# The forget gates' eight columns join the values' weights, and three rotating banks serve the projections beside attention

## The chip, the cores and the metric

The kernel is one program that runs on all 8 cores of a Trainium2 chip, one batch row on each core. The cores share nothing. The time is device microseconds of the slowest core. A core has TensorE (PE, matmuls into eight PSUM banks of 128 x 512 f32), VectorE (DVE), ScalarE (ACT), GpSimd (POOL) and DMA queues. Each engine runs its own instructions in the order in which they are written, and engines wait for each other with semaphores.

## What is computed

Two layers, each on a sequence of 2048 rows of width 1024. The part that matters is the combined projection and the forgetting attention:

```
h = rmsnorm(x, g_mix_pre) * (1.0 + scale_m[:, None]) + shift_m[:, None]
z = h @ w_in
q, k, v, fl, pu, ch, cb, cc, gl = jnp.split(z, cuts, axis=-1)   # 512, 512, 512, 8, 256, 256, 256, 256, 3072
log_f = jax.nn.log_sigmoid(fl + b_f); cum_f = jnp.cumsum(log_f, axis=1)     # 8 heads of 64
logits = q @ k^T * 64**-0.5 + cum_f[query] - cum_f[key]; causal mask; softmax; @ v
```

The rest of a layer is a pooling branch and a short convolution on `pu, ch, cb, cc`, gates `gl` that merge three branches, an output projection, and a squared-ReLU MLP of width 4096 with sandwich norms and a residual.

## The kernel before

The activations are kept transposed in four token tiles of 512 (`H[:, t, k, :]`, t = 0 to 3, eight chunks k of 128 features). Weights pass through a ring of three slots in SBUF. Each slot holds one tile of 8 x 512 columns, which POOL's DMA queue loads when the last group that reads the slot's former tile is done (`next_weights`).

**The projections q, k, v and f.** For each token tile there are four v units, one for each block of 128 tokens (`v_unit`, i = 0 to 3), four k units, one small unit for the running sum of the forget gates (`cum_unit`), and four q units (`qk_unit`). A unit is one accumulation group of eight matmuls (k = 0 to 7) into one PSUM bank. In a v unit the stationary operand is `H[:, t, k, i*128:(i+1)*128]` and 512 columns of weights stream past it. Beside each of these eight matmuls stands a second one with the same stationary operand and the 8 columns of the forget gates (L607), into another bank, `fbank`, which all four units of the tile share. So a token tile has 32 such pairs, and the two layers have 256.

**Where they run.** Tiles 0 and 1 are projected before attention, in a stretch of 24 units (`stretch`, units 198 to 221; for layer 1 this lies behind layer 0's MLP). The groups there rotate through banks 0 to 4, and bank 5 takes f and cum in turn. ScalarE and VectorE empty the banks between their own work on the norms of the next tiles, each in a fixed order: odd units on ACT (L953, L946, L972/L974), even ones on DVE (L1260, L1253, L1272/L1274). Tiles 2 and 3 are projected in between the steps of attention (`filling`), v, k, cum, q of tile 2 in part 0, those of tile 3 in part 1, and then 32 p2 units in part 2. These alternate between banks 5 and 6; bank 7 takes f, cum and the pool units. DVE empties all of them.

**Attention.** One step (g, h, j) handles 512 queries, one head and 128 keys: a logits matmul (L685, banks 0 to 2 in turn), exp on ACT (L991), a causal mask on POOL (L1682) for the diagonal blocks, and, four steps later, the product with the values (L700, bank 3 or 4 by the head's parity). A table `QUOTA` gives how many matmuls (pairs, in a v unit) of the filling go in after the logits of each step: 3 in each of the first 32 steps, about 1.5 in each of the next 64. `COST` gives a unit's size in that count, and `ENDS` the step behind which ACT and DVE handle a finished unit. During the first two query tiles DVE divides by the sums of two heads with one reciprocal of 3.35 us (L1338, `divide_pair`), which stands in DVE's order between the evictions. In the first eight steps ACT and DVE also modulate tile 3 (L939, L1224).

`turn` is the variable that all rotations share: `next_bank` and the picks of `filling` advance it, so the number of groups so far sets the bank with which the next stretch begins. After attention `gates` rotates through all eight banks.

Of the kernel before, what the change touches and what calls it, by code (L numbers as in the profile page):

```python
# [6 lines left out]
F32 = mybir.dt.float32  # L7
BF16 = mybir.dt.bfloat16
# [5 lines left out]
KD = 8  # L14
# [115 lines left out]
def qkv_items(t):  # L130
    return ([("v", t, i) for i in range(4)] + [("k", t, c) for c in range(4)] + [("cum", t)] +
            [("q", t, c) for c in range(4)])
# [13 lines left out]
COST = {"v": 8, "k": 8, "q": 8, "p2": 8, "cum": 1, "pool": 1}  # L146
# [120 lines left out]
TILES = 31  # L267


def tile_no(key):  # L270

    return {"v": 0, "k": 1, "q": 2, "p2": 3, "p4": 5, "p5": 13, "f2": 15, "f3": 23}[key[0]] + (
        key[-1] if len(key) > 2 else 0)
# [5 lines left out]
def build_nc():  # L279
# [9 lines left out]
    w_f_d = nc.dram_tensor("w_f", [DEPTH, 128, KD, 8], F32, kind="ExternalInput").ap()  # L289
# [6 lines left out]
    with ExitStack() as st:  # L296
# [10 lines left out]
        ring = sb("ring", [128, RING, 4096], BF16)  # L307
# [6 lines left out]
        wf_bf = sb("wf_bf", [128, KD, 8], BF16)  # L314
# [96 lines left out]
        def k8(s):  # L411
            return ring[:, s, :].rearrange("p (k n) -> p k n", k=KD)

        def k32(s):
            return ring[:, s, :].rearrange("p (k n) -> p k n", k=32)
# [10 lines left out]
        wf_in = Sig(sem("wf_in"))  # L426
# [42 lines left out]
            cons_in, c_in, wf_in, sc_ready, sqy_ready, sqx_ready, sqf_ready, sum_ready, rstd_ready, h_ready,  # L469
# [53 lines left out]
        def tensor_program(e):  # L523
# [65 lines left out]
            def v_unit(l, t, i, pick, fbank):  # L589

                if i == 0:
                    if t == 0:
                        e.wait_ge(wf_in.sem, wf_in[l])
# [5 lines left out]
                    open_bank(("f", l, t), fbank)  # L599
                s = ring_slot(("v", l))  # L600
                out, full = pick(("v", l, t, i))
                for k in range(KD):
                    lhs = H[:, t, k, i * 128:(i + 1) * 128]
                    mv = e.matmul(out[:], lhsT=lhs, rhs=k8(s)[:, k, :], start=k == 0, stop=k == KD - 1)  # L604
                    if k == KD - 1:
                        mv.then_inc(full, 1)
                    mf = e.matmul(ps[fbank][:, i * 8:(i + 1) * 8], lhsT=lhs, rhs=wf_bf[:, k, :],  # L607
                                  start=k == 0, stop=k == KD - 1)
                    if i == 3 and k == KD - 1:
                        mf.then_inc(banks.full[fbank], 1)  # L610
                    yield

            def cum_unit(l, t, fbank):

                out, full = open_bank(("cum", l, t), fbank)
# [37 lines left out]
            def filling(l):  # L653

                def pick(key):
# [1229 lines left out]
```

## Time and profile before

| | us |
|---|---|
| median of 3 runs | 2113.19 (2112.69 to 2113.33) |
| the profiled execution, its time | 2113.34 |
| its span (slowest core; the others 2108.3 to 2111.7) | 2111.7 |
| PE busy | 2023.8 (96%) |
| DVE / ACT / POOL busy | 1152.3 / 1042.9 / 248.9 |

About 1.6 us of the time lie around the span. The profile page gives busy times, what each group of instructions costs and what ended the idle time before it; the timeline gives single instructions with their start, their duration and, in brackets, the idle time before them and its releaser. A matmul of 512 columns is listed with 0.38 us, but the next one starts 0.216 us after it, as they are pipelined; what a matmul costs is read from starts. Layer 0 projects tiles 0 and 1 from 46 to 100 us and runs attention from 100 to 334 us; layer 1 does so from 1072 to 1120 us and from 1120 to 1354 us.

### The profile page before, as it was taken

Reading aid. Unit: us, or ns where it says so; the run is one execution under the profiler, and the core shown is the slowest. Engines: PE = TensorE matmul, PEld = TensorE weight load, DVE = VectorE, ACT = ScalarE, POOL = GpSimd, SP = SyncE. Lnnn points to the kernel's source line nnn. Section 1 sums busy time; section 2 is a strip of 40 time slices with the busy share of each in tenths; the row PEclk is TensorE's granted clock in tenths of the full one; section 3 lists DMA queues with packets and bytes.
Section 4 is the critical chain, followed back from the end, with each engine's and each line's share of the span. In section 5 each row is a group of like instructions: output and inputs, shape, how many; then the busy total and the mean of one; then the engine's idle time right before and its main releaser. Section 6 shows DMA issues by size and latency. Waiting matters only on the chain.

```text
span 2111.7 us, 31481 instructions; the slowest of 8 cores (2108.3 to 2111.8 us)
## 1 busy us (share of the span) xinstructions
PE 2023.8 (96%) x9856; PEld 930.8 (44%) x9856; DVE 1152.3 (55%) x1655; ACT 1042.9 (49%) x1791; POOL 248.9 (12%) x472
## 2 busy tenths in 40 slices
PE   2989999999999999999998999999999999999995
PEld 1444444444444444444444444444444444444442
DVE  1467866787578400851156786666747851154214
ACT  2789994222586311652147999722237652133211
POOL 5032241000000000000022223200000000000000
PEclk9999999999999999999999999999999999999998
DMA  9403005666366444574431301444534655558452
GB/s 176 128 2 61 14 9 88 101 102 100 100 140 151 72 77 80 114 188 78 80 81 41 61 2 21 66 78 73 94 101 108 120 112 80 80 109 195 76 80 80
DMA packets 27662, 185.84 MB, mean 88 GB/s; under 512 B 3952, under 2 KB 4080, under 8 KB 8944
## 3 DMA queue, kind: packets, MB, share of 16 engines
q0 software_dynamic: 19216, 130.13, 37.5%
q1 hardware_dynamic: 8288, 53.69, 7.5%
q8 instruction: 88, 1.44, 0.3%
q14 instruction: 70, 0.57, 0.1%
HBM read 282.47 MB, written 25.17 MB: 146 GB/s over the span
## 4 chain that ended last, share of the span: by engine, by line
PE 88%; DVE 4%; DMA 2%; issue 2%; ACT 2%; POOL 1%; DVEq 0%; ACTq 0%; another core or an unknown queue 0%; POOLq 0%
PE ps L765 21%; PE ps L776 21%; PE ps L724 15%; PE ps L685 5%; PE ps L739 5%; PE ps L700 5%; PE ps L638 5%; PE ps L754 4%; PE ps L628 3%; DMA X<-xT 2%; PE ps L604 2%; DVE xr L1338 1%; PE ps L549 1%; DVE X L1247 1%; PE ps L583 1%
## 5 line engine op out<-in xcount | busy, mean ns | idle before, releaser
L765 PE MATMUL ps<-H,ring 128*128 128x512 bf16 x2048 | 446.6, 379 | 0.0
L776 PE MATMUL ps<-M,ring 128*128 128x512 bf16 x2048 | 444.0, 379 | 0.0
L991 ACT ACTIVATE X<-ps,bias_sb 128x512 bf16<-128x512 f32 (+3 forms) x640 | 360.9, 631 | 27.2 <-PE ps L685 22.7
L724 PE MATMUL ps<-H,ring 128*128 128x512 bf16 x1536 | 362.8, 379 | 0.0
L765 PEld LDWEIGHTS ps<-H,ring 128*128 128x128 bf16 x2048 | 200.4, 98 | 241.6
L776 PEld LDWEIGHTS ps<-M,ring 128*128 128x128 bf16 x2048 | 200.4, 98 | 241.6
L1078 ACT ACTIVATE Y<-ps 128x512 f32<-128x512 f32 x192 | 114.0, 597 | 297.3 <-PE ps L724 297.2
L946 ACT ACTIVATE Y<-ps 128x512 f32<-128x512 f32 x100 | 59.4, 594 | 361.0 <-PE ps L776 361.0
L724 PEld LDWEIGHTS ps<-H,ring 128*128 128x128 bf16 x1536 | 150.1, 98 | 180.7
L700 PE MATMUL ps<-X,M 128*128 128x512 bf16 (+3 forms) x640 | 220.9, 347 | 4.2 <-POOL X L1682 4.1
L1580 POOL DMA_DIRECT2D ring<-w_tiles x94 | 50.2, 535 | 1151.0 <-PE ps L765 440.2
L638 PE MATMUL ps<-H,ring 128*128 128x512 bf16 x512 | 183.6, 379 | 0.8 <-DVE X L1274 0.8
L1458 DVE TENSOR_TENSOR Y<-ps,Y 128x512 f32<-128x512 f32 x192 | 131.8, 690 | 96.1 <-ACT Y L1078 94.6
L1494 DVE TENSOR_TENSOR M<-bias_sb 128x512 bf16<-128x512 f32 x128 | 88.4, 691 | 109.3 <-ACT bias_sb L1104 109.0
L685 PE MATMUL ps<-M 128*128 128x512 bf16 (+3 forms) x416 | 141.7, 342 | 5.2 <-ACT X L991 2.6
L628 PE MATMUL ps<-H,ring 128*128 128x512 bf16 x512 | 134.0, 379 | 7.6 <-DVE X L1274 5.8
L1350 DVE RECIPROCAL xr<-ps 64x512 f32<-64x512 f32 x32 | 107.2, 3352 | 42.1 <-PE ps L700 42.0
L1104 ACT ACTIVATE bias_sb<-ps 128x512 f32<-128x512 f32 x128 | 76.0, 594 | 108.7 <-PE ps L765 100.0
L1682 POOL TENSOR_SCALAR_AFFINE_SELECT X<-X 128x128 bf16<-128x128 bf16 x256 | 85.4, 343 | 343.6 <-ACT X L991 338.0
L1508 DVE TENSOR_TENSOR xr<-xr,bias_sb 128x512 f32<-128x512 f32 x21 | 14.6, 693 | 195.9 <-ACT bias_sb L890 195.9
L754 PE MATMUL ps<-M,ring 128*128 128x512 bf16 x512 | 118.0, 379 | 0.0
L1494 DVE TENSOR_TENSOR M<-sqy 128x512 bf16<-128x512 f32 x104 | 71.8, 690 | 70.6 <-ACT sqy L1104 70.5
(149 smaller groups left out, 2194.2 us busy)
## 6 DMA issues: line engine op xcount, KB each, us to landing
ring<-w_tiles POOLq DMA_DIRECT2D x94, 1024.0 KB, 9.9
X<-w_ada POOLq DMA_DIRECT2D x20, 1024.0 KB, 10.0
xmix<-M SPq DMA_DIRECT2D x4, 2048.0 KB, 10.2
xff<-X SPq DMA_DIRECT2D x4, 2048.0 KB, 7.5
X<-xmix SPq DMA_DIRECT2D x4, 2048.0 KB, 13.8
Y<-xT POOLq DMA_DIRECT2D x4, 1024.0 KB, 31.0
X<-xT SPq DMA_DIRECT2D x2, 2048.0 KB, 12.8
M<-xT SPq DMA_DIRECT2D x2, 2048.0 KB, 9.7
```

What stands on the lines that cost most here:

```text
L628: mm = e.matmul(out[:], lhsT=k8(s)[:, k, c * 128:(c + 1) * 128], rhs=H[:, t, k, :], start=k == 0, stop=k == KD - 1)
L638: mm = e.matmul(out[:], lhsT=k8(s)[:, k, n * 128:(n + 1) * 128], rhs=H[:, t, k, :], start=k == 0, stop=k == KD - 1)
L685: e.matmul(out[:, off:TT], lhsT=kT[:, j // 4, h // 2, j % 4 * 128:(j % 4 + 1) * 128], rhs=q[:, h // 2, off:TT], start=True, stop=True).the ...
L700: mm = e.matmul(ps[b][:, off:TT], lhsT=V_sb[:, j, h // 2, h % 2 * 64:h % 2 * 64 + 128], rhs=PT[:, n % 8, off:TT], start=j == 0, stop=j == ...
L724: mm = e.matmul(out[:], lhsT=k8(s)[:, k, b * 128:(b + 1) * 128], rhs=H[:, t, k, :], start=k == 0, stop=k == KD - 1)
L754: mm = e.matmul(out[:], lhsT=k8(s)[:, k, c % 4 * 128:(c % 4 + 1) * 128], rhs=merged[:, t, k, :], start=k == 0, stop=k == KD - 1)
L765: mm = e.matmul(out[:], lhsT=k8(s)[:, k, cc * 128:(cc + 1) * 128], rhs=H[:, hf * 2 + tl, k, :], start=k == 0, stop=k == KD - 1)
L776: mm = e.matmul(out[:], lhsT=k32(s)[:, kc, :], rhs=aT(kc, tl), start=kc == 0, stop=kc == 31)
L991: e.activation(out=PT[:, n % 8, off:TT], in_=ps[n % 3][:, off:TT], func=AF.Exp, bias=bias_sb[:, g, h, j:j + 1], scale=0.125).then_inc(bank ...
L1078: e.activation(out=gsl[:, i % 4, :], in_=ps[banks.at(key)][:], func=AF.Sigmoid).then_inc(banks.release(key), 1)
L1458: e.tensor_tensor(out=out, in0=ps[banks.at(key)][:], in1=gsl[:, i % 4, :], op=ALU.mult).then_inc(banks.release(key), 1)
L1494: e.tensor_tensor(out=aT(kc, tl), in0=relu_of(hf, i), in1=relu_of(hf, i), op=ALU.mult).then_inc(a_ready.sem, a_ready.mark((l, hf, i)))
```

## The change

The eight columns of the forget gates are put ahead of the 512 columns of v in one weight tile of 8 x 520 columns (the ring's slots grow to this), and the separate weights and their DMA go. A v unit becomes two groups, hf = 0 with columns 0 to 263 (8 for the gates, 256 for v) and hf = 1 with columns 264 to 519, each with its own bank. There are as many matmuls as before. A quota unit is now two matmuls of one group instead of a pair, so a half costs 4.

```
-COST = {"v": 8, "k": 8, "q": 8, "p2": 8, "cum": 1, "pool": 1}
+COST = {"v": 4, "k": 8, "q": 8, "p2": 8, "cum": 1, "pool": 1}
...
+                out, full = pick(("v", l, t, i, hf))
+                n0, n1 = ((0, 264), (264, V_COLS))[hf]
                 for k in range(KD):
-                    lhs = H[:, t, k, i * 128:(i + 1) * 128]
-                    mv = e.matmul(out[:], lhsT=lhs, rhs=k8(s)[:, k, :], start=k == 0, stop=k == KD - 1)
+                    mv = e.matmul(out[:, 0:n1 - n0], lhsT=H[:, t, k, i * 128:(i + 1) * 128], rhs=kv(s)[:, k, n0:n1],
+                                  start=k == 0, stop=k == KD - 1)
...
-                    mf = e.matmul(ps[fbank][:, i * 8:(i + 1) * 8], lhsT=lhs, rhs=wf_bf[:, k, :],
-                                  start=k == 0, stop=k == KD - 1)
...
-                def pick(key):
+                def pick3(key):
+                    turn[0] = (turn[0] + 1) % 3
+                    return open_bank(key, 5 + turn[0])
+
+                def pick2(key):
                     turn[0] = 1 - turn[0] % 2
                     return open_bank(key, 5 + turn[0])
```

In `filling`, v, k, cum and q now take `pick3`, that is, banks 5, 6 and 7 in turn, and p2 takes `pick2`, the old alternation. In the stretch before attention the halves rotate through banks 0 to 4 like the other groups, and bank 5 is left to cum. The evictions:

```
 (VectorE)
+                e.tensor_copy(out=vs, in_=pv)
...
+                e.tensor_tensor(out=sp_t[:, i * 8:i * 8 + 8], in0=ps[banks.at(key)][:, 0:8],
+                                in1=vec_sb[:, l, V_BF + i * 8:V_BF + i * 8 + 8], op=ALU.add).then_inc(banks.release(key), 1)
...
-                if not on_act(t, i):
-                    if i < 4:
-                        evict_v(l, t, i)
-                    elif i < 8:
+                if i < 4:
+                    evict_v(l, t, i, 0)
+                    if t >= 2:
+                        evict_v(l, t, i, 1)
+                elif not on_act(t, i):
+                    if i < 8:
```

DVE empties every first half (a copy of 256 columns and an add of 8, which replaces the one add of 32 in `forget_gates`), ACT every second half of tiles 0 and 1, DVE those of tiles 2 and 3.

On PE in layer 0's attention, where the last two q groups of tile 2 (L628, L630 after) and the first v group of tile 3 (L604, L608) begin among the logits (L685, L691) and the value products (L700, L706), before:

```order
L628 MATMUL ps6<-H,ring 128x512 [waits bank6_free]
L628 MATMUL ps6<-H,ring 128x512 x2
L700 MATMUL ps4<-X,M 128x128 [waits masked_ready]
L685 MATMUL ps0<-M 128x256 [waits bank0_free]
L628 MATMUL ps6<-H,ring 128x512 x3
L700 MATMUL ps3<-X,M 128x512 [waits bank3_free,masked_ready]
L685 MATMUL ps1<-M 128x128 [waits bank1_free]
L628 MATMUL ps6<-H,ring 128x512 x2
L628 MATMUL ps5<-H,ring 128x512 [waits bank5_free]
```

And after, from the same place:

```order
L630 MATMUL ps5<-H,ring 128x512 [waits bank5_free]
L630 MATMUL ps5<-H,ring 128x512 x2
L706 MATMUL ps4<-X,M 128x128 [waits masked_ready]
L691 MATMUL ps0<-M 128x256 [waits bank0_free]
L630 MATMUL ps5<-H,ring 128x512 x3
L706 MATMUL ps3<-X,M 128x512 [waits bank3_free,masked_ready]
L691 MATMUL ps1<-M 128x128 [waits bank1_free]
L630 MATMUL ps5<-H,ring 128x512 x2
L630 MATMUL ps6<-H,ring 128x512 [waits bank6_free]
```

The order is the same, the banks are not: before, q2 wrote the bank of q0 (6) and q3 that of q1 (5); now q2 writes the bank that cum had (5) and q3 that of q0 (6). The next group, v of tile 3, then takes q1's bank, its second half q2's, and the first half of the second block q3's.

On PE at the start of layer 1's attention, the last groups of the stretch and the first logits, before:

```order
L628 MATMUL ps4<-H,ring 128x512 [waits bank4_free]
L628 MATMUL ps4<-H,ring 128x512 x7
L628 MATMUL ps0<-H,ring 128x512 [waits bank0_free]
L628 MATMUL ps0<-H,ring 128x512 x7
L685 MATMUL ps0<-M 128x512 [waits bank0_free,bank2_free,bank3_free,qzero_ready]
```

And after:

```order
L630 MATMUL ps2<-H,ring 128x512 [waits bank2_free]
L630 MATMUL ps2<-H,ring 128x512 x7
L630 MATMUL ps3<-H,ring 128x512 [waits bank3_free]
L630 MATMUL ps3<-H,ring 128x512 x7
L691 MATMUL ps0<-M 128x512 [waits bank0_free,bank1_free,bank2_free,qzero_ready]
```

Before, the last q group had bank 0, which the first logits need; now it has bank 3, and q2, in bank 2, is in the way of the third logits only. (In layer 0 the last q group moves from bank 4 to bank 2.)

On PE at the end of layer 1's attention, the last value product and the first gates (L724, L730; branch products L739, L745), before:

```order
L700 MATMUL ps4<-X,M 128x128 [waits masked_ready]
L724 MATMUL ps1<-H,ring 128x512 [waits ring1_in,bank1_free]
L724 MATMUL ps1<-H,ring 128x512 x7
L739 MATMUL ps2<-M,ring 128x512 [waits bank2_free,att_ready]
L739 MATMUL ps2<-M,ring 128x512 x3
L724 MATMUL ps3<-H,ring 128x512 [waits bank3_free]
```

And after:

```order
L706 MATMUL ps4<-X,M 128x128 [waits masked_ready]
L730 MATMUL ps2<-H,ring 128x512 [waits ring1_in,bank2_free]
L730 MATMUL ps2<-H,ring 128x512 x7
L745 MATMUL ps3<-M,ring 128x512 [waits bank3_free,att_ready]
L745 MATMUL ps3<-M,ring 128x512 x3
L730 MATMUL ps4<-H,ring 128x512 [waits bank4_free]
```

The rotation is one bank further on: the second gate group now takes bank 4, which the last head's values hold until DVE has divided them. In layer 0 the gates begin with bank 1 as before.

## Rows read from the trace of the kernel before

**Rows 1.** The page's part 1: busy us (share of the span) xinstructions.
```profile
PE 2023.8 (96%) x9856; PEld 930.8 (44%) x9856; DVE 1152.3 (55%) x1655; ACT 1042.9 (49%) x1791; POOL 248.9 (12%) x472
```
**Rows 2.** Waits of PE: line waited for whom: us in total, times, longest.
```profile
PE ps L628 <- DVE X L1274: 5.8, 2, 3.1
...
PE ps L604 <- DVE X L1274: 2.1, 2, 1.1
PE ps L628 <- DVE M L1253: 1.8, 2, 0.9
PE ps L604 <- DVE Gh L1298: 1.7, 1, 1.7
```
**Rows 3.** Groups by line and shape, PE: count, busy us, mean ns of one, idle before.
```profile
L607 PE MATMUL ps<-wf_bf,H 128*128 128x8 bf16 x256 | 43.8, 171 | 0.0
```
**Rows 4.** Timeline, PE, stretch before layer 0's attention: start us, us, instruction.
```profile
51.79 0.38 PE L604 MATMUL ps<-ring,H 128*128 128x512 bf16 x1
...
56.12 0.38 PE L604 MATMUL ps<-ring,H 128*128 128x512 bf16 x1
...
62.08 3.61 PE L628 MATMUL ps<-H,ring 128*128 128x512 bf16 x16
```
**Rows 5.** Timeline, PE, in attention: a matmul of 256 columns and the next.
```profile
117.52 0.27 PE L700 MATMUL ps<-X,M 128*128 128x256 bf16 x1
...
117.63 0.33 PE L685 MATMUL ps<-M 128*128 128x384 bf16 x1
```
**Rows 6.** Groups by line and shape, ACT: exp from PSUM of 256 columns.
```profile
L991 ACT ACTIVATE X<-ps,bias_sb 128x256 bf16<-128x256 f32 x64 | 30.8, 481 | 0.6
```
**Rows 7.** Timeline of layer 0's attention around the q groups, DVE and PE.
```profile
127.64 3.34 DVE L1338 RECIPROCAL xr<-xr 128x512 f32<-128x512 f32 x1
...
133.29 1.41 PE L628 MATMUL ps<-H,ring 128*128 128x512 bf16 x3 [3.11 <-DVE X L1274]
133.89 0.69 DVE L1274 CAST X<-ps 64x512 bf16<-64x512 f32 x1
...
137.40 0.68 DVE L1272 CAST M<-ps 64x512 bf16<-64x512 f32 x1 [2.82 <-PE ps L628]
...
144.58 0.38 PE L604 MATMUL ps<-ring,H 128*128 128x512 bf16 x1 [1.07 <-DVE X L1274]
```
**Rows 8.** Timeline, the same place in layer 1.
```profile
1149.69 3.35 DVE L1338 RECIPROCAL xr<-xr 128x512 f32<-128x512 f32 x1
...
1155.30 0.81 PE L628 MATMUL ps<-H,ring 128*128 128x512 bf16 x3 [2.72 <-DVE X L1274]
...
1164.90 0.38 PE L604 MATMUL ps<-ring,H 128*128 128x512 bf16 x1 [1.07 <-DVE X L1274]
```
**Rows 9.** Timeline, first steps of layer 0's attention: first exp, a modulation, first k group.
```profile
101.56 0.69 ACT L991 ACTIVATE X<-ps,bias_sb 128x512 bf16<-128x512 f32 x1
...
105.89 0.81 ACT L939 ACTIVATE H<-sqx,mod_sb,der 128x512 bf16<-128x512 f32 x1 [0.45 <-DVE sqx L1224]
...
113.53 0.38 PE L628 MATMUL ps<-H,ring 128*128 128x512 bf16 x1
```
**Rows 10.** Timeline, the same in layer 1: last q eviction, first logits, first k group.
```profile
1121.13 0.59 ACT L974 ACTIVATE M<-ps 64x512 bf16<-64x512 f32 x1
1122.19 0.65 PE L685 MATMUL ps<-M 128*128 128x512 bf16 x3 [2.33 <-ACT M L974]
...
1135.93 0.38 PE L628 MATMUL ps<-H,ring 128*128 128x512 bf16 x1
```
**Rows 11.** Busy us by stretch, layer 1; the number after POOL is PE's granted clock.
```profile
1123.10:1126.60 3.50, 3.50 (x17) 1.41 (x16) 0.00 (x0) 3.44 (x7) 0.87 (x3) 0.52 0.00 0
```
**Rows 12.** Timeline, layer 1's first gates: second gate group, division of the last head.
```profile
1356.38 1.89 PE L724 MATMUL ps<-H,ring 128*128 128x512 bf16 x8
1357.49 0.69 DVE L1353 TENSOR_TENSOR M<-ps,xr 64x512 bf16<-64x512 f32 x1
```
**Rows 13.** Timeline, before layer 0's attention: softplus of tile 1, its sum on PE.
```profile
90.63 0.23 ACT L960 ACTIVATE sp_t<-sp_t 128x32 f32<-128x32 f32 x1
...
91.01 0.37 PE L620 MATMUL ps<-sp_t,cons_sb 128*128 128x32 f32 x2
```

More of the change, by code:

```diff
@@ L130, in qkv_items @@
 def qkv_items(t):
-    return ([("v", t, i) for i in range(4)] + [("k", t, c) for c in range(4)] + [("cum", t)] +
+    return ([("v", t, i, hf) for i in range(4) for hf in range(2)] + [("k", t, c) for c in range(4)] + [("cum", t)] +
             [("q", t, c) for c in range(4)])
@@ L587, in y_stats, with v_unit @@
                     mm.then_inc(banks.full[b], 1)
[L589 to L593, printed above, removed]
+            def v_unit(l, t, i, hf, pick):
+                if i == 0 and hf == 0:
                     if (l, t) == (0, 0):
@@ L598, in v_unit, with cum_unit @@
                         e.wait_ge(h_ready.sem, h_ready[l, "p1", t, KD - 1])
[L599 removed]
                 s = ring_slot(("v", l))
[L601 removed]
+                out, full = pick(("v", l, t, i, hf))
+                n0, n1 = ((0, 264), (264, V_COLS))[hf]
                 for k in range(KD):
[L603 to L604 removed]
+                    mv = e.matmul(out[:, 0:n1 - n0], lhsT=H[:, t, k, i * 128:(i + 1) * 128], rhs=kv(s)[:, k, n0:n1],
+                                  start=k == 0, stop=k == KD - 1)
                     if k == KD - 1:
                         mv.then_inc(full, 1)
[L607 to L615 removed]
+                    if k % 2 == 1:
+                        yield
+            def cum_unit(l, t, pick):
+                out, full = pick(("cum", l, t))
                 if (l, t) == (0, 0):
@@ L783, in qkv_unit @@
                 if i < 4:
-                    yield from v_unit(l, t, i, pick, 5)
+                    for hf in range(2):
+                        yield from v_unit(l, t, i, hf, pick)
                 elif i < 8:
@@ L789, in qkv_unit @@
                 if i == 7:
-                    yield from cum_unit(l, t, 5)
+                    yield from cum_unit(l, t, lambda key: open_bank(key, 5))
             def stretch(l, units):
@@ L1274, in evict_q @@
                 e.tensor_copy(out=q_odd(t)[64:128, c, :], in_=ps[banks.at(key)][64:128, :]).then_inc(banks.release(key), 1)
-            def forget_gates(l, t):
-                key = ("f", l, t)
-                e.wait_ge(*banks.filled(key))
-                if t > 0:
-                    e.wait_ge(*banks.filled(("cum", l, t - 1)))
-                elif l > 0:
-                    e.wait_ge(*banks.filled(("cum", l - 1, 3)))
-                e.tensor_tensor(out=sp_t[:], in0=ps[banks.at(key)][:, 0:32], in1=vec_sb[:, l, V_BF:V_BF + 32],
-                                op=ALU.add).then_inc(banks.release(key), 1)
             def attention_bias(l, t):
@@ L1689, in attention @@
                         what = item[0]
-                        if what in ("v", "k", "q") and item[1:] == (3, 3):
+                        if what in ("k", "q") and item[1:] == (3, 3) or item == ("v", 3, 3, 1):
                             next_weights()
@@ L1868 @@
         "w_tiles": np.stack([_tiles(w_in[l], w_branch[l], w_out[l], w_ff1[l], w_ff2[l]) for l in range(DEPTH)]),
-        "w_f": np.stack([_tile(w_in[l, :, C_F:C_F + 8]).reshape(128, KD, 8) for l in range(DEPTH)]),
+        "w_v": np.stack([_tile(np.concatenate([w_in[l, :, C_F:C_F + 8], w_in[l, :, C_V:C_V + 512]], axis=1))
+                         for l in range(DEPTH)]),
         "w_pool": np.ascontiguousarray(w_pool, np.float32),
```

81 lines of the change are left out of this document (43 added, 38 removed).

## The prediction

> **What bounds the kernel now.** I read the page's busy times first: PE works 2023.8 of 2111.7 us [rows 1], so a change in PE's own work or in what it waits for is worth what it is worth, unless another engine stands close behind. Then the waits of PE [rows 2]: in the stretches that the change touches it waits for DVE to empty a projection's bank, 5.8 + 2.1 + 1.8 us, and 1.7 us for the bank that f and cum share (`Gh`). Then the timeline around each of these waits, to see what is late next. The waits come from one pattern: DVE runs a reciprocal of 3.35 us and cannot empty a bank meanwhile [rows 7], while PE has two banks and 3 matmuls of a group per step.
>
> **A v unit on PE.** 18 pairs take 56.12 - 51.79 = 4.33 us, 0.2406 us each, and a 512-column matmul alone takes (3.61 - 0.38)/15 = 0.215 us [rows 4]; the 8 columns cost 0.025 us, though they are 0.003 us of streaming. The listed 0.17 us of one [rows 3] are latency, not cost. In the new form both matmuls are long enough for the next load of weights: one of 256 columns in attention is followed after 117.63 - 117.52 = 0.11 us [rows 5]. A new pair is 0.11 + 0.11 + 0.003 = 0.223 us and saves 0.0175 us, 4.5 us over 256 pairs [rows 3] if all of it reached the end. It doesn't, since in several stretches PE is not late:
>
> *Before layer 0's attention: +0.2 us.* The 64 pairs (1.1 us) and the 1.7 us wait for f's bank [rows 2] look like 2.8 us. But the second halves go to ACT, which here is busy with norms, and the new rotation uses two of five banks per token block. In tile 0 the second half of block 1 can be emptied only when ACT has squared the next x, which waits for its DMA, and k0 needs that bank. In tile 1, when PE no longer waits for `Gh`, it waits for q2's bank (DVE empties it behind the cum chain) and for ACT's squares. At the end softplus of tile 1 finishes at 90.63 + 0.23 = 90.86 and PE takes the sum at 91.01 [rows 13]: PE cannot come earlier than ACT. ACT has as many instructions of a v tile more as it has less work in each (four of 256 columns for two of 512). So from -0.5 to +1.5, and I take 0.2.
>
> *First steps of layer 0's attention: +0.8 us.* ACT sets the pace here (an exp and a modulation per step). The last q group now has bank 2, so the third logits wait for it, but the first exp starts behind the same eviction anyway, and PE arrives level. ACT waited 0.45 us for a product that stood behind the first v eviction on DVE [rows 9]; with half the eviction there it doesn't. After that PE is late again, and some 20 of 32 pairs count: 20 x 0.0175 = 0.35.
>
> *k groups, both layers: +0.9 us each.* The waits for `M` L1253 (1.8 us, 2 times [rows 2]) are k3 for k1's bank behind a reciprocal. With three banks k3 takes k0's, emptied before it. They go.
>
> *q groups and v of tile 3, the large term.* Before: reciprocal at 127.64; q2 waits 3.11 us for q0's bank; the next v group waits 1.07 us for q3's at 144.58 [rows 7]. Now q2 takes cum's bank and doesn't wait. But what follows is DVE's order, which has not changed: q0, q1 evicted by 133.89 + 0.69 = 134.6; q2 (four casts of 0.7 for two groups) by 136.0; the second reciprocal and its product, 3.35 + 0.7, by 140.1; q3 by 141.5. q2's eviction no longer waits for PE (2.82 us idle before [rows 7]). PE needs 1164.90 - 1.07 - 1155.30 = 8.5 us at full clock from q2's start to v's block 1 [rows 8]. Without its wait it starts q2 at 133.29 - 3.11 = 130.2 and reaches the first half of block 1, which needs q3's bank, at about 138.7. It waits 2.9 us there and starts at 141.6 in place of 144.58: **+2.9 us** [rows 7], though both old waits (4.2 us) and a slow clock behind the first one are gone. The wait has moved. In layer 1 the same span was 1164.90 - 1149.69 = 15.2 us [rows 8], and 13.9 us is what the chain takes: **+1.3 us**, with a wait of 2.6 us left. Behind this point 24 pairs of tile 3 in each layer: 2 x 0.43 = 0.9. In layer 0 the first p2 group waits for q1's bank in place of q2's: 0.4.
>
> *First steps of layer 1's attention: +3.0 us.* PE waits 2.33 us for the bank of the last q group [rows 10], and then runs 3.5 us at a granted clock of 0.52 [rows 11], which is the 1.2 GHz level, while v's first groups and with them DVE and ACT are late. Now the first two logits go at once and the third waits for q2's eviction, about 1 us. The first exp follows ACT's eviction, at 1121.13 + 0.6 = 1121.75. In layer 0 the first k group came 113.53 - 101.56 = 12.0 us after the first exp [rows 9], without a slow clock; with the gain above, 11.2. That gives 1132.95 against 1135.93 [rows 10]. I count what PE saves in layer 1's stretch before attention as nothing: ACT's chain of norms, which ends in that eviction, isn't shortened, DVE gets some 0.5 us more work per tile there (my estimate from the halves below), in one long run of residuals, and PE will wait for banks behind it. This term's ends are -1 and +1.5.
>
> *Layer 1's first gates: -1.5 us.* The second gate group wanted its bank at 1356.38; it now is bank 4, which DVE frees at 1357.49 + 0.69 = 1358.18 [rows 12]. 1.8 us of new wait, less 0.3 of an old one two groups later.
>
> **The price of split evictions.** An exp of 256 columns from PSUM takes 0.48 us on ACT [rows 6], one of 512 0.69 [rows 9]: two halves cost 0.27 us more than a whole. For DVE no row has 256 columns; a half lies between 0.35 (half of 0.69 [rows 7]) and the whole 0.69, and nearer to the first, as ACT's does; I take 0.42, so a v unit costs DVE 2 x 0.42 + 0.1 in attention against 0.6. 16 units of tiles 2 and 3, 5 us over both layers, and it stands in waits of DVE for PE. If it doesn't, it delays the chains above by up to 0.4 us each. The Trainium skill ("VectorE: DVE Perf Modes", section on the TRN2 errata) speaks against such a split: the latency is paid per instruction, so tiles should have 512 elements or more. Its PSUM row, 172 + columns at 1.2 GHz, gives an estimate of 0.36 and 0.57 us for ACT, 0.14 us more for two halves where the rows say 0.27; by it the sum would be the same.
>
> **DMA.** The separate load of gate weights goes and the v tile grows by the same bytes. Ring loads are issued in the same places of POOL's queue. Nothing, or a few tenths at the start.
>
> **Sum.** Layer 0: 0.2 + 0.8 + 0.9 + 2.9 + 0.45 + 0.4 = 5.6. Layer 1: 3.0 + 0.9 + 1.3 + 0.45 - 1.5 = 4.1. From the profiled 2113.34 us, 0.15 above the median of the runs: 2113.3 - 9.7 = **2103.6 us**.
>
> **The rivals.**
> *All waits go (2098).* If DVE gets through its chain before PE needs q3's bank (its two reciprocals further apart than the old rows make me think), the 2.9 and 2.6 us go too: 2103.6 - 5.5 = 2098.1. Against it: the chain is back to back in the rows. Chance 0.15.
> *The clock falls in the new waits (2107.5).* Waits of 3.11 and 2.33 us were followed by a slow stretch [rows 11], one of 2.72 us was not [rows 8]. A fall costs half of 3.5 us. Two or three falls at the new waits (2.9, 2.6 and 1.8 us) add 3.5 to 5: 2107 to 2109. Chance 0.22.
> *The waits only move (2110.5).* ACT and DVE, not PE, set the first steps and the chain at the q groups: then only k3's waits, the gate's loss and the slow clocks count, 1.8 - 1.5 + 2 x 1.6 = 3. Chance 0.1.
> *Slower (2125).* Loads of weights aren't hidden behind half-size matmuls. A load is 930.8/9856 = 0.094 us long [rows 1], and if it stood half open at each of 512 matmuls, a pair would be 0.223 + 0.094 = 0.317 us, 0.076 more than now: 19.5 us, less some 8 us of bank terms that stay: 2125. It decides from about 0.03 us per matmul (8/256). The Trainium skill ("TensorE: Matmul & The Clock Gate", "Back-to-back issue gap") says that load and matmul together set the spacing in a real stream, with 81 ns in place of 56 at 128 columns. Against it stands the 0.11 us of [rows 5], where a load went in too. Chance 0.03.
>
> **How the numbers follow.** The forecast has 0.5, with the range 2101 to 2106 of its own. The rivals have 0.15, 0.22, 0.1 and 0.03. A range for 8 in 10 reaches from the first rival to the second: 2097 to 2109. A measurement of this kernel tells about 0.2% (4.2 us) from no change, so faster means below 2109.0. Faster: 0.5 + 0.15 + nearly all of 0.22 = 0.86; same: most of 0.1 and a little of the others, 0.10; slower 0.04.
>
> **What would show it.** v pairs 0.223 us apart (240 would refute the first term); no wait of q2, k3; a wait of 2.5 to 3 us at the first half of v's block 1 of tile 3 in both layers, its releaser the cast L1290; the second gate group of layer 1 waiting about 1.8 us for DVE; layer 0's attention beginning within 0.5 us of before; the first k group of layer 1 11 to 12 us behind the first exp. It is wrong if ACT or DVE turns out to be the releaser in the first steps with more than before, or if the clock falls at the new waits.

## The result and the profile after

The changed kernel takes **2110.3 us** in the median, the kernel before 2113.4 us; the ratio is 0.9984 with a 95% interval of 0.9977 to 0.9991. The sign of the forecast was right and its size was not: 3 us in place of 9.7, outside the range of 2097 to 2109, and within the 0.2% that I had called no change. The profiled execution took 2110.86 us, with a span of 2109.3 us on core 1.

In all that follows the metric is the slowest of eight cores, and the cores differ, so I also give the span of a core. In some executions the cores of one die ran at a lower granted clock; a mean span counts only the cores of dies at 0.99 or more. For the changed kernel that mean is 2107.0 us, 3.3 below the time; for the kernel before, in the second set of runs below, 2110.2 and 3.0 below.

The page's part 1, changed kernel, answers to [rows 1]:

```profile
PE 2023.8 (96%) x9856; PEld 949.4 (45%) x9856; DVE 1155.7 (55%) x1703; ACT 1045.1 (50%) x1799; POOL 249.1 (12%) x470
```

PE's busy time is the same to the tenth: the cheaper matmul slots don't show in it. Waits of PE in the changed kernel, core 1 (line waited for whom: us in total, times, longest), against [rows 2]:

```profile
PE ps L608 <- DVE X L1290: 4.2, 2, 2.1
PE ps L691 <- ACT X L998: 4.2, 12, 0.5
...
PE ps L630 <- ACT M L959: 2.0, 1, 2.0
PE ps L730 <- DVE M L1359: 1.8, 1, 1.8
...
PE ps L691 <- DVE M L1290: 1.2, 1, 1.2
PE ps L630 <- DVE X L1290: 1.1, 2, 0.6
PE ps L691 <- ACT M L981: 1.1, 1, 1.1
```

The waits of 3.1 and 2.7 us of q groups, and those of k3, are gone. In their place stand 2.1 us at a value group (L608) and 0.6 us at q3 (L630) in each layer, and in layer 0 1.1 us at the third logits, for q2's bank (L981). Two more did not exist: 2.0 us for ScalarE's eviction of second halves (L959) and 1.8 us at the gates (L730). Where they stand in time, changed kernel, core 1, PE (start us, us, instruction, idle time ahead of it and who ended it):

```profile
57.95 5.30 PE L630 MATMUL ps<-H,ring 128*128 128x512 bf16 x16 [2.00 <-ACT M L959]
...
135.01 0.38 PE L630 MATMUL ps<-H,ring 128*128 128x512 bf16 x1 [0.56 <-DVE X L1290]
...
143.52 0.47 PE L608 MATMUL ps<-ring,H 128*128 128x264 bf16 x2 [2.11 <-DVE X L1290]
...
1121.53 0.27 PE L691 MATMUL ps<-M 128*128 128x256 bf16 x1 [1.21 <-DVE M L1290]
...
1354.28 1.89 PE L730 MATMUL ps<-H,ring 128*128 128x512 bf16 x8 [1.79 <-DVE M L1359]
```

The first is k0 of layer 0's tile 0. The second is q3 of tile 2, which waits for q0's bank; q2, the group ahead of it, doesn't wait. The third is the first half of block 1 of tile 3. ScalarE's timeline shows what k0 waits for:

```profile
56.39 1.15 ACT L859 ACTIVATE sqx<-X 128x512 bf16<-128x512 f32 x2 [6.26 <-DMA X<-xT]
57.44 0.36 ACT L959 ACTIVATE M<-ps 128x256 bf16<-128x256 f32 x1
57.71 1.14 ACT L859 ACTIVATE sqx<-X 128x512 bf16<-128x512 f32 x2
58.74 0.37 ACT L959 ACTIVATE M<-ps 128x256 bf16<-128x256 f32 x1
```

ScalarE sits 6.26 us in front of the square of the next x, whose DMA lands at 56.4; the second half of block 1 is queued behind it. VectorE's timeline shows why the first half of block 1 waits: its bank was q3's, whose last cast (142.67) stands behind a reciprocal. Core 1:

```profile
137.78 3.35 DVE L1344 RECIPROCAL xr<-xr 128x512 f32<-128x512 f32 x1
...
142.67 0.69 DVE L1290 CAST X<-ps 64x512 bf16<-64x512 f32 x1
143.40 0.42 DVE L1269 CAST M<-ps 128x256 bf16<-128x256 f32 x1
143.74 0.15 DVE L1275 TENSOR_TENSOR sp_t<-ps,vec_sb 128x8 f32<-128x8 f32 x1
143.81 0.41 DVE L1267 CAST M<-ps 128x256 bf16<-128x256 f32 x1
144.15 3.34 DVE L1344 RECIPROCAL xr<-xr 128x512 f32<-128x512 f32 x1
```

Then the granted clock, changed kernel, core 1, stretches of 2 us (us, then busy us and count of PE, PEld, DVE, ACT, POOL, then PE's granted clock, DMA share, GB/s):

```profile
56.00:58.00 2.00, 0.05 (x1) 0.08 (x2) 0.00 (x0) 1.61 (x4) 0.00 (x0) 1.00 1.03 242
58.00:60.00 2.00, 2.00 (x6) 0.75 (x7) 0.00 (x0) 1.70 (x5) 0.00 (x0) 0.59 1.02 184
60.00:62.00 2.00, 2.00 (x6) 0.70 (x5) 0.69 (x1) 1.99 (x6) 0.00 (x0) 0.56 1.07 176
141.50:143.50 2.00, 0.00 (x0) 0.01 (x1) 1.91 (x4) 1.68 (x4) 0.99 (x3) 1.00 0.04 8
143.50:145.50 2.00, 1.98 (x8) 0.94 (x9) 2.00 (x4) 0.57 (x1) 1.88 (x2) 0.55 0.00 0
```

Behind both waits PE runs near 0.5, the 1.2 GHz level. Such a fall takes 1.7 us each time, read as what the granted clock lacks to 1.00 over its stretch. Read the same way on every core up to 2080 us, in stretches of 2 us that are named by their starts, the kernel before has 14 of them on its eight cores: at 130 to 134 us on six, and in layer 1 at 1118 to 1122 on five and at 1152 to 1154 on the other three, so that every core has one or two. The changed kernel has 12: one at 58 (core 1), four at 140 to 142, one at 1120, six at 1156 to 1158. Its cores with one fall span 2105.6 to 2106.7 us, those with two 2108.8 to 2109.3.

The fall at 1120 us (core 3) has no wait of 2 us ahead of it. The waits there are 1.23 and 0.42 us:

```profile
1118.79 0.27 PE L691 MATMUL ps<-M 128*128 128x256 bf16 x1 [1.23 <-DVE M L1290]
...
1120.30 0.22 PE L691 MATMUL ps<-M 128*128 128x128 bf16 x1 [0.42 <-ACT X L998]
```

```profile
1120.00:1122.00 2.00, 1.58 (x9) 0.85 (x10) 1.09 (x3) 2.00 (x5) 0.83 (x2) 0.72 0.01 4
1122.00:1124.00 2.00, 2.00 (x11) 1.31 (x10) 0.98 (x2) 1.36 (x4) 0.90 (x3) 0.50 0.00 0
```

The two kernels by stretches, in us between starts of PE's first instructions (core 0 of before is its slowest, core 1 of the changed kernel its slowest; falls in brackets):

```
stretch                                  forecast   before c0   changed c0   changed c1
first value matmul to first logits, L0      -0.2      53.9        54.6       57.1 (1)
to the sums (cum) of tile 2                 -1.7      24.4        23.4       23.5
to the sums of tile 3                       -3.3      46.1 (1)    43.0       44.6 (1)
to the gates                                -0.4     163.0       162.5      162.5
to layer 1's first value matmul              0       738.6       739.0      739.0
to the sums of tile 2, L1                   -3.9      74.7 (1)    71.4       71.5
to the sums of tile 3                       -1.7      44.1        44.7 (1)   43.0
to the gates                                 0       162.8       162.6      162.5
to the last statistics                      +1.5     736.7       738.1      738.2
all of these                                -9.7    2044.3      2039.3     2041.9
```

### The profile page after: what moved, and what is told of

Read it like the earlier page. It is cut to its first block, busy times and chain, and to the rows that moved or that the text cites. A ratio compares the mean times of both kernels' runs of the same rounds, so it can differ in the third digit from the quotient of the medians.

```text
span 2109.3 us, 31580 instructions; the slowest of 8 cores (2105.6 to 2109.3 us)
## 1 busy us (share of the span) xinstructions
PE 2023.8 (96%) x9856; PEld 949.4 (45%) x9856; DVE 1155.7 (55%) x1703; ACT 1045.1 (50%) x1799; POOL 249.1 (12%) x470
## 4 chain that ended last, share of the span: by engine, by line
PE 85%; DVE 5%; issue 3%; ACT 3%; DMA 2%; POOL 1%; DVEq 0%; ACTq 0%; POOLq 0%
PE ps L771 21%; PE ps L782 21%; PE ps L730 15%; PE ps L691 5%; PE ps L745 5%; PE ps L706 5%; PE ps L640 5%; PE ps L760 3%; PE ps L630 3%; DMA X<-xT 2%; PE ps L608 1%; DVE Y L1251 1%; DVE X L1254 1%; PE ps L556 1%; ACT H L946 1%
## 5 line engine op out<-in xcount | busy, mean ns | idle before, releaser
L730 PE MATMUL ps<-H,ring 128*128 128x512 bf16 x1536 | 362.8, 379 | 1.8 <-DVE M L1359 1.8
L730 PEld LDWEIGHTS ps<-H,ring 128*128 128x128 bf16 x1536 | 150.1, 98 | 182.7 <-issue 2.3
L706 PE MATMUL ps<-X,M 128*128 128x512 bf16 (+3 forms) x640 | 221.7, 348 | 4.3 <-POOL X L1684 4.1
L691 PE MATMUL ps<-M 128*128 128x512 bf16 (+3 forms) x416 | 142.4, 343 | 6.0 <-ACT X L998 3.3
L630 PE MATMUL ps<-H,ring 128*128 128x512 bf16 x512 | 135.7, 383 | 3.1 <-ACT M L959 2.0
```

The source lines that it names most:

```text
L630: mm = e.matmul(out[:], lhsT=k8(s)[:, k, c * 128:(c + 1) * 128], rhs=H[:, t, k, :], start=k == 0, stop=k == KD - 1)
L691: e.matmul(out[:, off:TT], lhsT=kT[:, j // 4, h // 2, j % 4 * 128:(j % 4 + 1) * 128], rhs=q[:, h // 2, off:TT], start=True, stop=True).the ...
L706: mm = e.matmul(ps[b][:, off:TT], lhsT=V_sb[:, j, h // 2, h % 2 * 64:h % 2 * 64 + 128], rhs=PT[:, n % 8, off:TT], start=j == 0, stop=j == ...
L730: mm = e.matmul(out[:], lhsT=k8(s)[:, k, b * 128:(b + 1) * 128], rhs=H[:, t, k, :], start=k == 0, stop=k == KD - 1)
```

## The experiments

The first four ran on one chip, on which the kernel before had a mean core span of 2112.1 us; all four are told by cores 0 to 3. The next four ran beside a kernel before of 2110.2 us (core) and 2113.1 us (time), the last three beside one of 2110.6 and 2113.6.

**1. VectorE empties the second halves of layer 0's tile 0.**

```
 scalar:  -    if t < 2:
          +    if t < 2 and (l, t) != (0, 0):
 vector:  -    if t >= 2:
          +    if t >= 2 or (l, t) == (0, 0):
```

> The changed kernel, with layer 0's tile 0 alone moved: VectorE, idle there, empties both halves of each value block, so that k0's bank no longer hangs behind ScalarE's squares that wait for the DMA of x. My theory (the changed kernel loses its gain on the slowest core at this wait of 0.9 to 2.4 us, and in the slow clock that follows where it is 2 us or more): the wait at k0 is gone on all cores, no core shows a low clock at 58 to 62 us, attention of layer 0 starts 53.5 to 54 us after the first value matmul on every core (54.1 to 57.1 before this edit), the time is 2106.0 to 2107.5, ratio to the kernel before 0.9970. Rival A (the norms' chain of ScalarE sets the start of attention, so the wait only moves to a later statistics or sum matmul): attention starts at the same 54.5 us on the undisturbed cores and the time is 2108.5 to 2110.5. Rival B (the slow stretch on single cores has nothing to do with this wait): some core still falls by 3 us and the time stays at 2109 to 2111.

The wait at k0 is gone and no fall follows; core 0, PE:

```profile
46.10 9.47 PE L608 MATMUL ps<-ring,H 128*128 128x264 bf16 x64 [6.17 <-DMA ring<-w_v]
55.62 3.40 PE L630 MATMUL ps<-H,ring 128*128 128x512 bf16 x15
```

Attention starts 53.3, 53.7, 53.6 and 53.7 us after the first value matmul on cores 0 to 3 (54.6, 57.1, 54.7, 54.8 in the changed kernel): my theory on the start holds, rival A doesn't. Run 2, on the same chip and without this edit, has 53.9, 54.6, 54.0 and 54.8 us, so the edit is worth 0.7 us on the mean there. A core's span was 2107.1 us, 5.1 below the kernel before on this chip. The time of 2106.0 to 2107.5 that I had written was missed by cores 2 and 3 (2110.1 and 2109.4 us), because they lost 2.8 and 2.9 us of granted clock from 909 us on, in the dense matmuls of ff1, where PE waits for nothing. That meets rival B's 3 us, but it is not a fall of the kind above: the clock is at 0.81 and not at 0.5, and stays there for 15 us (core 2):

```profile
912.00:916.00 4.00, 4.00 (x17) 1.67 (x16) 1.38 (x2) 0.99 (x3) 0.00 (x0) 0.81 0.98 240
```

I have no cause for it. It came on cores 2 and 3 of this chip in three kernels (here, in run 2, and at 916 us in run 4) and not in run 3, so a mean over four cores of this chip can carry 1.4 us of it. That no core fell at 58 us here shows little, as none did in runs 2 and 5 either, with the wait in place.

**2. Gates start at bank 1.**

```
      attention(l)
 +    turn[0] = 0
      gates(l)
```

> The changed kernel with the bank counter set to 0 where the gates begin: layer 1's second gate group then takes bank 3, as in the kernel before, and not bank 4, which the last head's division frees. My theory (that wait, 1.79 us, stands at the end of the path): it goes, an old wait of 0.28 us two groups later comes back, the time falls by 1.5 to 2108.8, all cores shift by the same. Rival (the wait hides ScalarE's or VectorE's own backlog there and shows up again in the next gate groups): under 0.5 us, 2109.8 to 2110.5.

Core 0 has no wait at the second gate group in place of 1.79 us, the old 0.28 us behind it are back, and its stretch from the gates to the last statistics is 736.6 us in place of 738.1. A core's span is 2105.9 us, 6.2 below before. The gates' bank costs 1.5 us, as forecast.

**3. The third bank alone, with whole value groups.**

```
 +    def pick3(key):
 +        turn[0] = (turn[0] + 1) % 3
 +        return open_bank(key, 5 + turn[0])
 -    yield from cum_unit(l, t, 7)
 +    yield from cum_unit(l, t, pick3)
 -    yield from qk_unit(l, what, t, item[2], pick)
 +    yield from qk_unit(l, what, t, item[2], pick3)
```

> The kernel before, with one part of the change alone: in attention k groups, q groups and the sums (cum) rotate over three banks; value groups stay whole, on two, with the separate matmuls of 8 columns on bank 7. My theory (banks, not matmul slots, bring the gain inside attention): k3's waits (0.9 us, two) and q2's (3.1 and 2.7) are gone, a wait of 2 to 3 us stands at the second value block of tile 3, layer 0's attention takes 229.5 to 231.5 us in place of 233.4 and layer 1's 229.5 to 231 in place of 231.6, the time is 2109.5 to 2111, ratio 0.9985; the wait of 2.33 us at the first logits of layer 1 stays. Rival (the gain comes from the halves, a third bank for whole groups only moves the wait to the value blocks): 2112.5 to 2113.5.

```profile
131.61 0.38 PE L628 MATMUL ps<-H,ring 128*128 128x512 bf16 x1 [0.95 <-DVE X L1278]
...
140.11 0.38 PE L604 MATMUL ps<-ring,H 128*128 128x512 bf16 x1 [1.93 <-DVE X L1278]
```

k3's and q2's waits are gone, q3 waits 0.95 us, and 1.93 us stand at the second value block. Attention takes 229.2 us in both layers on core 0 (233.5 and 231.6 before). A core's span is 2106.0 us (interval 2104.9 to 2107.1), 6.1 below before. The whole change gave 3.4 beside its own kernel before (run 5), but on another chip. On this one it was only run with one of its costs taken away: 2107.1 in run 1 and 2105.9 in run 2. With 0.7 and 1.5 us added for these edits it would be at 2107.4 to 2107.8 here, my estimate, 4.5 below before, so the bank alone gives some 1.6 us more than the whole; each of these means is good to about 1 us. The banks bring the gain, and I had expected too little of them.

**4. The merged matmuls alone, all groups of attention on two banks.**

```
 -    yield from v_unit(l, t, item[2], item[3], pick3)
 +    yield from v_unit(l, t, item[2], item[3], pick2)      (k, q the same; cum on bank 7)
```

> The changed kernel with the other part alone: the gate columns in the value weights, two groups of 264 and 256 columns, but in attention all groups on two banks and the sums on bank 7, as before. My theory: k3's and q2's waits of the kernel before come back (0.9 and 3 us in each layer), the start of layer 0 loses 0.5 to 3 us as in the changed kernel, the matmul slots of tiles 2 and 3 give 0.9 per layer and layer 1's stretch ahead of attention some 0.5 to 1 plus the wait of 2.33 us; together no gain: 2112.5 to 2114.5, ratio 1.000. Rival (the matmul slots alone bring the gain, 256 x 0.0175 = 4.5 us): 2109 to 2110.

2118.8 us per core, **6.7 us slower** than before; neither I nor the rival had that. Core 0:

```profile
132.40 0.81 PE L630 MATMUL ps<-H,ring 128*128 128x512 bf16 x3 [2.72 <-DVE X L1290]
...
143.19 0.65 PE L608 MATMUL ps<-ring,H 128*128 128x256 bf16 x4 [1.96 <-DVE X L1290]
```

Halves use two banks up per block, so with two banks q2's wait stays and the value groups wait nearly 2 us more behind the same chain of VectorE, with a fall of the clock behind each (132 and 142 us). VectorE now takes 0.75 us for a block, from the start of its first cast to what comes next (143.40 to 144.15 us in the changed kernel), where a whole one took 0.61; kernel before, core 0:

```profile
144.46 0.69 DVE L1260 CAST M<-ps 128x512 bf16<-128x512 f32 x1
145.07 3.34 DVE L1338 RECIPROCAL xr<-xr 128x512 f32<-128x512 f32 x1
```

**5. The changed kernel again,** beside runs 6 to 8.

> The changed kernel once more, unedited, as the partner of the three runs beside it: 2109.2 to 2111, a core's span 2107.0 on the mean. So far the trace shows that each fall of PE's clock costs 1.7 us of granted clock on the core where it happens, and that it happens at waits of 2 us or more at k0 and at the first half of value block 1 of tile 3 on some cores and not on others.

2110.65 us, a core's span 2106.7 us, 3.4 below before. On the eight cores eleven falls, again at 140 to 142 and at 1154 to 1158 us. Core 1 had none and took 2104.6 us; those with two took 2107.8 to 2109.0 us. Core 5 had one and took 2104.5 us, as its attention began 1.3 us earlier than core 1's (53.6 and 54.9 us after the first value matmul).

**6. Edits 1 and 2 together.**

> The changed kernel with both edits so far: VectorE empties both halves in layer 0's tile 0, and the gates of layer 1 begin with bank 1. My theory (the start's wait and the gates' wait are two costs of the change that add up): per core 1.0 from the first and 1.5 from the second against the changed kernel, a core's span 2104.5 on the mean, the time 2107.3 to 2108.3, ratio to the kernel before 0.9975. Rival (what is taken away at one end comes back as a fall of the clock elsewhere, so the slowest core gains nothing): 2109 to 2110.5, a core's mean 2106 to 2107.

2108.2 us, a core's span 2104.55: 2.2 below the changed kernel where 2.5 was my sum. The costs add up: with 1.5 for the gates, as in run 2, 0.7 are left for the start. The falls at 138 to 140 and at 1156 us stay (seven on four cores).

**7. The third bank with whole groups, and the rotation shifted at layer 1's entry.**

```
      elif u >= U_QKV[0]:
 +        if u == U_QKV[0] and l >= 0:
 +            turn[0] = 4
```

> The kernel before with the third bank for k, q and cum, and in addition the bank counter set to 4 where the projections of layer 1 begin, so that their last q group has bank 3 and the first logits need not wait for its eviction (2.32 us before). Value groups stay whole. My theory (the gain of the changed kernel at layer 1's entry comes from this accident of the rotation, not from the merged matmuls): layer 1's attention begins 47.5 to 48 us after its first value matmul in place of 49.9, no fall of the clock at 1116 to 1120; a core's span 2103.5 to 2104.5, the time 2106 to 2107.5, ratio 0.9965: faster than the changed kernel without its matmuls. Rival (ACT's eviction ahead of the first exp sets the pace there): the wait moves into the first steps, a core's span 2105.5 to 2106, time 2108.

The first logits wait 0.84 us in place of 2.32 and attention begins 47.5 us after the first value matmul, with no fall there. Yet a core's span is 2107.2 us, the time 2110.9: a miss. The shift goes on through attention and the gates. Core 0, waits of PE:

```profile
PE ps L604 <- DVE X L1280: 4.0, 2, 2.0
PE ps L628 <- DVE sp_t L1289: 2.1, 2, 1.0
```

k groups wait 1.0 us twice for the bank of the gates' columns, and the wait of 1.79 us at the gates is there too. A phase that helps at one place is paid for at two others.

**8. One division a step later.**

```
 -    heads = {n + LAG + (3 if i < 16 else 1): i ...}
 +    heads = {n + LAG + (4 if i == 5 else 3 if i < 16 else 1): i ...}
```

> The changed kernel with one division on VectorE (heads 4 and 5 of tile 0) one step later, behind the eviction of the last q group of tile 2 and not ahead of it. My theory (the wait of 2.11 us at the first half of value block 1 of tile 3 is the order of VectorE's queue): that wait goes; one of 1 to 1.8 us comes at the second half, behind the same reciprocal; the falls of the clock at 140 and 1156 to 1160 us, on 4 and 6 of 8 cores, go with it. A core's span falls by 0.5 x 2 from the waits and 1.7 x 1.2 from the falls: 2104 on the mean, time 2106.5 to 2108. Rival A (the wait only moves, VectorE's work there is what bounds): span and falls as in the changed kernel, 2109 to 2111. Rival B (slower): the later division holds back ScalarE's sums and with them an output bank of attention: a new wait of L706 or L691, 2111 to 2113.

VectorE and PE, core 0:

```profile
135.18 0.69 DVE L1290 CAST X<-ps 64x512 bf16<-64x512 f32 x1
135.91 3.35 DVE L1344 RECIPROCAL xr<-xr 128x512 f32<-128x512 f32 x1
```

```profile
139.79 0.38 PE L691 MATMUL ps<-M 128*128 128x512 bf16 x1 [0.61 <-ACT X L998]
...
145.53 0.38 PE L608 MATMUL ps<-ring,H 128*128 128x256 bf16 x2 [1.19 <-DVE sp_t L1275]
```

q3's bank is empty at 135.9, ahead of the reciprocal. 0.61 and 1.19 us of wait have taken the place of 2.11, hardly less in sum, but cores 0 to 5 of this execution show **no fall at all** up to 2080 us. The time is 2106.95 us and a core's span 2104.6: 2.1 below the changed kernel, and its falls (1.4 per core in run 5) are 1.4 x 1.7 = 2.3. Without falls the changed kernel takes 43.0 us from the sums of tile 2 to those of tile 3, in either layer, and this run 42.9 and 42.8. What the wait of 2.11 us cost was the clock behind it.

**9. The changed kernel with edits 1, 2 and 8.**

> The changed kernel with all three edits: VectorE empties both halves in layer 0's tile 0, one division a step later behind the last q eviction of tile 2, gates of layer 1 from bank 1. My theory (three separate costs: the start 1.0 us, the gates' bank 1.5 us, the wait of 2.11 us with the clock's falls behind it 2.1 us per core): no fall of the clock between 46 and 2080 us on any core, a core's span 2102 to 2102.7 on the mean, the time 2104 to 2105.5, ratio 0.996. Rival (with the start shorter or the gates earlier the clock falls at another wait, as each core seems to owe one fall): a core's span 2103.5 to 2105, time 2106.5 to 2108.

2105.1 us (ratio 0.996, 0.9946 to 0.9973), a core's span 2102.0 us, no fall on any core. The three costs add up as expected.

**10. The third bank, whole groups, and the later division.**

> The kernel before, value groups whole, with the third bank for k, q and cum and the division one step later; nothing else. My theory (with the third bank the merged matmuls bring nothing more, and the falls at the q groups are the division's order): no fall at 130 to 145 and 1150 to 1165 us, one stays on each core at 1116 to 1120 us behind the wait of 2.32 us at layer 1's first logits; a core's span 46.2 + 282.0 + 738.6 + 277.0 + 1.7 + 736.7 + 21.3 = 2103.5, time 2105.5 to 2106.5. Rival (whole groups hold two banks longer, so the later division makes a longer wait at the second value block than the halves do, 2.5 us or more): 2107.5 to 2109.

2103.2 us (ratio 0.995, 0.9934 to 0.9966), a core's span 2100.2. Both waits at the value block are gone, and better than my figure by 3.3 us: I had priced the edit at its falls alone, but with whole groups the waits of 1.9 us go too and 0.4 us come (the sums of tile 3 follow those of tile 2 after 41.7 us, 43.4 in run 3). Of the eight cores seven have one fall, at 1114 to 1116 us, behind the wait of 2.3 us at layer 1's first logits. Core 4 has the same wait and no fall, and is the fastest (2098.5 us). Core 1, then core 4:

```profile
1114.00:1116.00 2.00, 0.25 (x2) 0.00 (x0) 1.94 (x4) 1.98 (x4) 0.00 (x0) 1.00 0.00 0
1116.00:1118.00 2.00, 1.43 (x8) 0.71 (x9) 1.24 (x3) 1.06 (x3) 0.14 (x1) 0.90 0.00 0
1118.00:1120.00 2.00, 2.00 (x10) 0.82 (x9) 0.00 (x0) 2.00 (x5) 0.44 (x2) 0.50 0.00 0
```

```profile
1115.00:1117.00 2.00, 1.95 (x15) 0.89 (x14) 0.48 (x1) 1.73 (x3) 0.29 (x1) 1.00 0.00 0
1117.00:1119.00 2.00, 1.75 (x15) 0.85 (x14) 0.78 (x2) 2.00 (x5) 0.58 (x2) 1.00 0.00 0
```

**11. The same, with the rotation shifted for layer 1's entry alone** (`turn[0] = 4` at its projections, `turn[0] = 0` at its attention).

> As the run beside it, and the bank counter set to 4 where layer 1's projections begin and to 0 where its attention begins: the first logits of layer 1 wait 0.8 us and not 2.3, while attention and the gates rotate as in the kernel before. My theory (the 2.4 us at the entry are given back by ScalarE's pace in the first steps, and what is worth something is the fall of the clock that goes with the wait): no fall at 1116 to 1120 us, a core's span 1.7 to 2 us under the run beside it, 2101.5 to 2102, time 2103.5 to 2104.5, ratio 0.9955: as fast as the mended changed kernel or faster, without its matmuls. Rival (the entry's 2.4 us are worth themselves too): 2101.0 and less by core, time 2102.

**2101.4 us**, ratio 0.9943 (0.9930 to 0.9956), a core's span 2098.7 us, 1.5 below run 10 where I had 1.7 to 2; no fall on any core. The figures themselves lie in the rival's range because run 10 already came out 3.3 lower than I had it. Of the waits of PE in attention the longest at a projection is 0.9 us. From the first value matmul of layer 1 to the gates core 0 takes 275.0 us; core 4 of run 10, without a fall, took 275.9: the wait itself was worth 0.9 us. The other seven cores of run 10 took 277.1 to 277.5, so the fall cost 1.2 to 1.6 us of time there, less than the 1.7 us of clock. This is the fastest of all kernels, and its matmuls are those of the kernel before.

## Why the prediction was wrong

The steps in the order of the prediction:

*The matmul slot: right, and worth little.* A pair now takes (1080.03 - 1074.71)/24 = 0.222 us (forecast 0.223, 0.241 before):

```profile
1074.71 5.48 PE L608 MATMUL ps<-ring,H 128*128 128x264 bf16 x48
1080.03 7.07 PE L630 MATMUL ps<-H,ring 128*128 128x512 bf16 x32
```

Loads of weights stay hidden, and the rival of 2125 us is out (its 0.03 us, 8/256, are per pair, half of that per matmul). The Trainium skill ("TensorE: Matmul & The Clock Gate", "Back-to-back issue gap") has load and matmul together set the spacing in a real stream, 81 ns in place of 56 at 128 columns. The trace does not agree where it can be read: a slot of 256 columns is 0.11 us, as in [rows 5], and of 128 columns 0.06 us, with a load for each (core 1):

```profile
129.10 0.22 PE L706 MATMUL ps<-X,M 128*128 128x128 bf16 x1
129.16 0.27 PE L691 MATMUL ps<-M 128*128 128x256 bf16 x1
```

But run 9 against run 11, nearly the same rotation and the same order of divisions, 2102.0 against 2098.7 us per core, says that the merge costs 3.3 us here, with the bank phases that differ with it. In layer 1's attention run 9 takes 229.9 us and run 11 227.6, and from 1112 to 1175 us core 0's PE waits 5.7 us in run 9 and 2.9 in run 11. Two reasons stand in the code and the rows, and no run tells them apart: a block of halves takes two groups, so three banks hold one and a half blocks where two banks held two whole ones, and VectorE has 0.14 us a block more to do. Halves with the phases of run 11 were not run.

*The start of layer 0: wrong, and the first step that failed.* I wrote +0.2 with ends of -0.5 and +1.5; attention began 53.4 us after the first value matmul on the mean of the cores before, and begins 54.7 us after it now, a loss of 1.3; on core 1 it is 57.1. I had named the mechanism, the second half of block 1 behind the square that waits for x, but set against it 1.7 us of wait for `Gh` that I took for gained, and didn't work out when the DMA lands: the wait is 0.9 to 2.4 us from core to core. Run 1 shows the cost is this wait: 53.6 us on the mean of its cores. Run 2 beside it puts it at 0.7 us; 0.2 of the 1.3 are core 1's fall.

*First steps: wrong, the term is nothing.* I had PE late again behind the first logits, with 20 of 32 pairs and 0.45 us of ScalarE's counted. The first k group comes 11.97 us behind the first exp in both kernels, in layer 0, on every core [rows 9] (core 0, changed):

```profile
101.37 0.69 ACT L998 ACTIVATE X<-ps,bias_sb 128x512 bf16<-128x512 f32 x1
...
113.33 0.38 PE L630 MATMUL ps<-H,ring 128*128 128x512 bf16 x1
```

What PE saves it waits: 2.3 us on core 0 in place of 1.8, of which 1.07 for the q group on bank 2, which I had called level with ScalarE. *k3:* right, 0.9 us. Together 1.0 in place of 1.7 us.

*The q groups: mechanism right, a term mis-sized.* The wait moved to the first half of block 1, behind L1290, with 2.11 us where I said 2.9 and 2.6; q2 doesn't wait, as I said, but q3 waits 0.56 for q0's bank, which I had not priced. On cores without a fall the stretch gives 3.1 us in layer 0 (forecast 3.3). But the forecast let the clock's falls go with the old waits, and **they did not go: they moved with the wait**. In layer 1 the stretch loses 0.6 us on core 0, with a fall at 1156, and gains 1.1 on core 1, without. My rival "the clock falls in the new waits" had 0.22; it is what happened: each of the eight cores has a fall behind the wait of 2.11 us in one layer or in both. I had weighed it by a wait of 2.72 us without a slow stretch [rows 8], but that was core 0 alone: cores 1, 4 and 6 of the same trace fell there, at 1152 to 1154 us. The measured 2110.3 lies at another rival, "the waits only move" with 2110.5, and that is by chance: its slow clocks were to go, and they stayed, and the q groups of layer 0 did give their 3.1 us. By the sum, the falls alone or the start alone would have left the time inside the range; together with the smaller misses they did not.

*Layer 1's entry: +3.0 forecast.* With k3 3.3 us were measured where I had 3.9. The first exp comes 0.9 us earlier, as forecast, but the first k group follows it after 11.97 us and not 11.2, for the reason above. And 1.3 of the gain is the fall that core 0 of before has there (its cores without one take 73.3 us in that stretch, not 74.7), which on most cores the changed kernel has 35 us later.

*The gates: right,* 1.79 us of wait, 1.4 to 1.5 in all. *Split evictions:* a half takes 0.42 us on VectorE, as I had put it, but the next one starts before it ends, and a block costs 0.75 us from start to start, 0.14 more than a whole one, where I had 0.34 more. On ScalarE two halves of 0.37 us are 0.17 us more than a copy of 512 columns (0.58), where I had 0.27. The Trainium skill advises pieces of 512 elements or more ("VectorE: DVE Perf Modes", the TRN2 errata), as operands in SBUF cost their latency per instruction; these are read from PSUM, and the trace agrees in that a split costs more, by the 0.14 us.

In sum, forecast 9.7, measured per core 3.4. Of the missing 6.3 us (falls and start as means of eight cores, the rest from core 0) the falls, 1.5 left per core where I had none, are about 2.5, the start is 1.3 beside its one fall, the first steps of both layers are 1.3, and the chains without falls 0.8. The forecast was worked out from a core with two falls, while the cores before had 1.75 on the mean, so these parts are good to some 0.4 us. Another 0.4 are in the stretch between the layers, 739.0 us against 738.6; it was 738.6 again in the runs with edit 1, and I can't say why.

What stays open: why the clock falls on some cores and not on others behind the same wait, why it fell on core 3 at 1120 us behind waits of 1.23 and 0.42 us, and what brings the clock of 0.81 at 909 us.

## What to carry to other kernels

When a wait on PE is what you mean to remove, follow the chain of the releasing engine to the end and ask how long the wait is that will be left, and whether the clock falls behind it: here waits of 2.0 to 3.1 us cost 1.2 to 1.7 us more on the cores where it did, and splitting one in two by the order of the releaser (run 8) ended the falls though the waits were hardly shorter in sum. Test the parts of a change apart: here the third bank alone was worth some 1.6 us more than the whole, by the estimate in run 3, and the merge that gave the change its name cost 3 us with its phases. A rotation's phase is a part of the change too, and it should be set at each stage by hand, not inherited from the group count of the stage ahead.

## What I had not expected of the hardware

A wait of 2.1 us (PE idle from 141.4 to 143.5) is followed by a stretch at the 1.2 GHz level on one core and not on the next, with the same instructions. The metric takes the slowest core, so one more fall on one of eight is enough to hide a gain. In the changed kernel the cores lie 3.7 us apart, in run 11, where none has a fall, 2.4 (2097.4 to 2099.8 us). A single long wait is not needed: core 3 fell behind 1.23 and 0.42 us. And in the middle of unbroken matmuls two cores of a die were at 0.81 for 15 us, a loss of 2.8 us, while the other two stayed at 1.00.
